# Sparse attention over a paged cache: which pages are loaded first, by which engine, and when the second key scores run

### What does this kernel compute?

```python
def sparse_attend(q, kg, vg, valid):
    logits = jnp.einsum('bqhd,bqkhd->bqhk', q.astype(F32), kg.astype(F32)) * DH_A ** -0.5
    logits = jnp.where(valid[:, :, None, :], logits, -jnp.inf)
    p = jax.nn.softmax(logits, axis=-1)
    return jnp.einsum('bqhk,bqkhd->bqhd', p, vg.astype(F32))

def dsa_sample(q, k, v, qi, ki, wi, ck, cv, cki, page_table):
    ...
    isc = indexer_scores(qi, ki_all, wi)
    ...
    vals, sel = lax.top_k(isc, topk)
    ...
    kg = jnp.where(is_past, ck[phys, off].astype(k.dtype), gather_rows(k, new_i))
    vg = jnp.where(is_past, cv[phys, off].astype(v.dtype), gather_rows(v, new_i))
    return sparse_attend(q, kg, vg, jnp.isfinite(vals))
```

### What was edited?

The key pages of six sequences now take all six slots first; only sequences 6 and 7 are loaded into slots used before. The values of sequences 0 and 1 are sent by GpSimd, into slots 5 and 2, once the first group's keys are used; SyncE sends the other values. The first chunk of the second group's key scores now runs behind head 7's products and ahead of head 8's, the second chunk and the new keys after the heads; the second group's three chunks lie in banks 5, 6, 7 as before and the first group's in 6, 7, 5. ScalarE copies the first group's scores out behind head 5 rather than behind head 8. A key slot in pieces is multiplied in two parts per chunk. The sort's portions are one step smaller at heads 4, 5 and 6 and three larger at head 7.

```diff
-STEPS = (4, 8, 20, 29, 32, 35, SORTED + 2, SORTED + 5, SORTED + 9)
+STEPS = (4, 8, 20, 29, 31, 33, 35, SORTED + 5, SORTED + 9)
...
+KEY_BANKS = ((6, 7, 5), (5, 6, 7))
...
-        KEY_SLOTS = (0, 1, 2, 3, 0, 1, 2, 3)
-        KEY_LOADS = (1, 1, 1, 1, 2, 2, 2, 2)
-        VALUE_SLOTS = (4, 5, 0, 1, 2, 3, 4, 5)
-        VALUE_LOADS = (1, 1, 3, 3, 3, 3, 2, 2)
+        KEY_SLOTS = (0, 5, 2, 1, 4, 3, 0, 1)
+        KEY_LOADS = (1, 1, 1, 1, 1, 1, 2, 2)
+        VALUE_SLOTS = (5, 2, 0, 1, 3, 4, 5, 2)
+        VALUE_LOADS = (2, 2, 3, 3, 2, 2)
+        HALF_LANDED = (2, 5)
...
+        def key_parts(slot, ch):
+
+            def by_page(a):
+                return a.rearrange("p (j h n) -> p j h n", h=HP, n=P)
+
+            if slot == 5:
+                return [(0, 512, by_page(eight_pages[:, 4 * ch:4 * ch + 4].rearrange("p j n -> p (j n)")))]
+            if slot < 4:
+                return [(0, 512, by_page(slots[slot][:, 2048 * ch:2048 * ch + 2048]))]
+            if ch == 0:
+                return [(0, 384, by_page(spare[:, PIECES[0]:PIECES[2] + 512])), (384, 128, by_page(spare[:, PIECES[3]:PIECES[3] + 512]))]
+            return [(0, 256, by_page(spare[:, PIECES[4]:PIECES[5] + 512])), (256, 256, by_page(two_pages[:, :]))]
...
-            idx.read_numbers(sp, c, 2, 3)
+            idx.read_numbers(sp, c, 4)
             sp.wait_ge(c.pair_done, first + npairs)
             load("cache_k", 0, KEY_SLOTS[0])
-            load("cache_v", 1, VALUE_SLOTS[1])
-            load("cache_v", 0, VALUE_SLOTS[0], range(3, NPG))
+            load("cache_k", 1, KEY_SLOTS[1])
+            load("cache_k", 4, KEY_SLOTS[4], range(3, NPG))
             rk.shift_store(sp)
-            idx.read_numbers(sp, c, 4, 5)
+            idx.read_numbers(sp, c, 2, 3)
+            idx.read_numbers(sp, c, 5)
...
-            load("cache_k", 1, KEY_SLOTS[1])
+            load("cache_k", 3, KEY_SLOTS[3])
             rk.mask_load(sp)
             for u in range(4):
                 sp.wait_ge(S["is_sum"], 3 * u + 2)
-                load("cache_k", 2 + u // 2, KEY_SLOTS[2 + u // 2], range(4 * (u % 2), 4 * (u % 2) + 4))
+                b = 2 if u < 2 else 5
+                load("cache_k", b, KEY_SLOTS[b], range(4 * (u % 2), 4 * (u % 2) + 4))
             sp.wait_ge(S["is_used"], 12)
-            load("cache_v", 0, VALUE_SLOTS[0], range(3))
+            load("cache_k", 4, KEY_SLOTS[4], range(3))
...
             for u in range(2):
                 sp.wait_ge(S["kv_used"], 2 + 2 * u)
-                for b in range(4, 8):
+                for b in (6, 7):
                     load("cache_k", b, KEY_SLOTS[b], range(4 * u, 4 * u + 4))
...
+            pool.wait_ge(S["pool_moved"], 128)
+            for b in (0, 1):
+                for j in range(NPG):
+                    page = pool.value_load(table[0:1, bass.ds(b * NPG + j, 1)], min_val=0, max_val=c.n_pool - 1)
+                    if j == 0:
+                        pool.wait_ge(S["kv_used"], 4)
+                    pool.dma_start(page_of(VALUE_SLOTS[b], j),
+                                   c.ins["cache_v"][bass.ds(page, 1)].rearrange("a p n -> (a p) n")).then_inc(S["pool_moved"], 16)
             rk.zeros(pool)
...
-            def key_scores(g):
+            def key_scores(g, ch):
+
+                four = range(4 * g, 4 * g + 4)
+                c0, w = CHUNKS[ch]
...
+                if ch == 0:
+                    for b in four:
+                        pe.wait_ge(kv_landed[KEY_SLOTS[b]], 128 * KEY_LOADS[b])
+                out = B[KEY_BANKS[g][ch]]
+                for h in range(HP):
+                    for b in four:
+                        parts = [(o, n, a[:, :, h]) for o, n, a in key_parts(KEY_SLOTS[b], ch)] if ch < 2 else [(0, w, k[:, h, TP:NT])]
+                        for o, n, rhs in parts:
+                            mm = pe.matmul(out[32 * (b % 4):32 * (b % 4) + 32, o:o + n], qz[:, b, h], rhs, start=(h == 0 and o == 0), stop=(g == 0 and h == HP - 1),
+                                           skip_group_check=(g == 1))
...
                 if h == 2:
-                    key_scores(0)
+                    for ch in range(3):
+                        key_scores(0, ch)
+                if h == 6:
+                    key_scores(1, 0)
             probs_out(7)
             values(6)
             values(7)
             rk.decay_products(pe)
-            key_scores(1)
-
+            key_scores(1, 1)
+            rk.decays_taken(pe)
+            rk.rate_products(pe)
+            key_scores(1, 2)
+            rk.rates_taken(pe)
             pe.wait_ge(S["ms_done"], 1)
-            rk.rates_taken(pe)
...
                 if h >= 1:
                     pt_out(act, h - 1)
+                if h == 4:
+                    keys_out(0)
             norm(7)
             pt_out(act, 7)
-            keys_out(0)
             rk.decay_inputs(act)
```

More of the change, by code:

```diff
@@ L1626, in dsa_stage @@
         "ip_sum", "ip_rel", "ip_acc", "is_sum", "is_rel", "is_used", "is_out",
-        "tp_max", "tp_rep", "mp_done", "q_moved", "ts_max", "ms_done",
+        "tp_max", "tp_rep", "mp_done", "pool_moved", "ts_max", "ms_done",
         "sp_sum", "ri_done", "nb_done", "sp_exp", "pn_done", "pt_sum", "pt_out", "op_sum", "op_out",
@@ L1709, in load_halves @@
                     for e in range(2):
-                        load(src, b + e, slots_of[b + e], range(4 * u, 4 * u + 4), 4 + u)
+                        load(src, b + e, slots_of[b + e], range(4 * u, 4 * u + 4), HALF_LANDED[u])
             send_pair_loop(c, sp, stream, RING, 3)
@@ L1776, in gpsimd @@
             for s in range(4):
-                pool.dma_start(iss[:, s * KS:(s + 1) * KS], iq[quarter(s), 0:KS]).then_inc(S["q_moved"], 16)
-                pool.dma_start(iss[:, PAST + s * 8:PAST + s * 8 + 8], iq[quarter(s), KS:QW]).then_inc(S["q_moved"], 16)
+                pool.dma_start(iss[:, s * KS:(s + 1) * KS], iq[quarter(s), 0:KS]).then_inc(S["pool_moved"], 16)
+                pool.dma_start(iss[:, PAST + s * 8:PAST + s * 8 + 8], iq[quarter(s), KS:QW]).then_inc(S["pool_moved"], 16)
+            pool.wait_ge(S["pool_moved"], 128)
[6 more added lines that the diff above has]
+                                   c.ins["cache_v"][bass.ds(page, 1)].rearrange("a p n -> (a p) n")).then_inc(S["pool_moved"], 16)
             rk.zeros(pool)
@@ L1871, in values @@
                 mm.then_inc(S["op_sum"], 1)
-            def key_scores(g):
-                if g == 0:
+            def key_scores(g, ch):
+                four = range(4 * g, 4 * g + 4)
+                c0, w = CHUNKS[ch]
+                if g == 0 and ch == 0:
                     pe.wait_ge(v_done, 3)
                     pe.wait_ge(S["qz_done"], 1)
+                if g == 0 and ch == 2:
                     pe.wait_ge(S["is_out"], 2)
-                else:
[L1880 to L1896, removed]
@@ new lines, in key_scores @@
+                if g == 1 and ch == 0:
+                    pe.wait_ge(S["ks_out"], 3)
+                if ch == 0:
[8 more added lines that the diff above has]
+                                           skip_group_check=(g == 1))
@@ L1898, in tensor @@
+                if ch < 2:
+                    mm.then_inc(S["kv_used"], 2)
+                else:
+                    mm.then_inc(S["ks_sum"], 4)
             for h in range(8):
@@ L1961, in pages_landed @@
                 for b in seqs:
-                    pe.wait_ge(kv_landed[VALUE_SLOTS[b]], 128 * VALUE_LOADS[b])
+                    if b < 2:
+                        pe.wait_ge(S["pool_moved"], 384)
+                    else:
+                        pe.wait_ge(kv_landed[VALUE_SLOTS[b]], 128 * VALUE_LOADS[b])
             weights_transposed(0)
@@ L1975, in tensor @@
             rk.key_norms(pe)
-            pe.wait_ge(kv_landed[4], 256)
+            pe.wait_ge(kv_landed[HALF_LANDED[0]], 256)
             sample_values(range(4, 8), range(4))
-            pe.wait_ge(kv_landed[5], 256)
+            pe.wait_ge(kv_landed[HALF_LANDED[1]], 256)
             sample_values(range(4, 8), range(4, NPG + 1)).then_inc(S["kv_used"], 2)
@@ L2044, in keys_out @@
                     act.wait_ge(S["ks_sum"], 4 * g + 4)
-                    act.activation(sc[:, g, c0:c0 + w], B[5 + ch][:, 0:w], ACT.Copy).then_inc(S["ks_out"], 1)
+                    act.activation(sc[:, g, c0:c0 + w], B[KEY_BANKS[g][ch]][:, 0:w], ACT.Copy).then_inc(S["ks_out"], 1)
             def norm(h):
@@ L2218, in threshold @@
                 rk.all_mixed(dve)
-                dve.wait_ge(S["q_moved"], 128)
+                dve.wait_ge(S["pool_moved"], 128)
                 dve.max(newest[:, 0:8], iss[:, PAST:KEYS])
```

### What does the profiler show before the change?

How to read it: one execution, slowest core, us unless ns; L and a number is a source line. 1 busy time by engine, 2 the same in 40 slices (tenths; PEclk the granted TensorE clock), 3 DMA queues, 4 the chain that set the end, 5 groups by cost and what they waited for, 6 DMA issues and landing times.

```text
span 1444.3 us, 28367 instructions
## 1 busy us (share of the span) xinstructions
PE 1398.7 (97%) x11508; PEld 1288.7 (89%) x11508; DVE 1057.4 (73%) x1366; ACT 349.4 (24%) x670; POOL 353.8 (24%) x300
## 2 busy tenths in 40 slices
PE   9999999999988988999999999999999999999997
PEld 9999999996343987999999999999996669999996
DVE  6977686768877546797768697768677676887764
ACT  5111102002453434421110221110202455221100
POOL 0533212005400023453311253311200002543310
PEclk9999999999898999999999999999999879999998
DMA  8443542665787104644355344354261305444152
GB/s 324 169 155 113 193 164 89 223 218 171 272 292 284 55 3 179 226 152 169 116 186 201 139 157 164 117 189 169 89 215 65 145 34 226 174 152 170 53 171 79
DMA packets 63202, 233.40 MB, mean 162 GB/s; under 512 B 9019, under 2 KB 18816, under 8 KB 46204
## 3 DMA queue, kind: packets, MB, share of 16 engines
q1 hardware_dynamic: 50970, 224.82, 44.2%
q10 hardware_dynamic: 11554, 6.37, 1.5%
q0 software_dynamic: 576, 0.74, 0.2%
HBM read 225.67 MB, written 6.10 MB: 160 GB/s over the span
## 4 chain that ended last, share of the span: by engine, by line
PE 55%; DVE 2%; ACT 1%; DMA 1%; issue 1%; POOL 1%; DVEq 0%; ACTq 0%; POOLq 0%
PE psum L193 16%; PE psum L195 16%; PE psum L194 15%; PE psum L262 1%; PE psum L267 1%; PE psum L263 1%; DMA ring<-in_w_gu 1%; PE psum L393 0%; POOL ysq_ab_out L3097 0%; PE psum L389 0%; PE psum L386 0%; DMA ring<-in_w_cd 0%; PE psum L2942 0%; PE psum L2891 0%; PE psum L2822 0%
## 5 line engine op out<-in xcount | busy, mean ns | idle before, releaser
L193 PE MATMUL psum<-x_hi_r,pair_hi 128*128 128x288 f32 x1736 | 514.7, 296 | 3.0 <-PEq L123 2.2
L195 PE MATMUL psum<-x_hi_r,ring_r 128*128 128x288 f32 x1736 | 514.5, 296 | 0.0
L194 PE MATMUL psum<-x_lo_r,pair_hi 128*128 128x288 f32 x1608 | 474.8, 295 | 0.0
L188 DVE TENSOR_TENSOR ring_r<-ring,pair_hi 128x2048 fp32r<-128x2048 f32 (+1 forms) x129 | 336.2, 2608 | 26.8 <-ACT pair_hi L183 23.0
L193 PEld LDWEIGHTS psum<-x_hi_r,pair_hi 128*128 128x128 f32 x1736 | 328.1, 189 | 4.4 <-issue 3.2
L195 PEld LDWEIGHTS psum<-x_hi_r,ring_r 128*128 128x128 f32 x1736 | 327.7, 189 | 0.0
L194 PEld LDWEIGHTS psum<-x_lo_r,pair_hi 128*128 128x128 f32 x1608 | 303.5, 189 | 0.0
L193 PE MATMUL psum<-hidden_hi_r,down_hi 128*128 128x288 f32 x704 | 208.4, 296 | 0.0
L194 PE MATMUL psum<-hidden_r,down_hi 128*128 128x288 f32 x704 | 207.7, 295 | 0.0
L195 PE MATMUL psum<-hidden_hi_r,down_r 128*128 128x288 f32 x704 | 207.0, 294 | 0.0
L744 POOL TENSOR_TENSOR hidden<-silu,up 128x288 f32 x88 | 126.5, 1438 | 147.9 <-ACT silu L662 145.3
(11 more groups left out here) (562 smaller groups left out, 1866.6 us busy)
## 6 DMA issues: line engine op xcount, KB each, us to landing
ring<-in_w_gu SPq DMA_DIRECT2D x87, 1024.0 KB, 4.9
down<-in_w_down SPq DMA_DIRECT2D x64, 704.0 KB, 4.2
ring<-in_w_ab SPq DMA_DIRECT2D x18, 1024.0 KB, 5.2
ring<-in_w_cd SPq DMA_DIRECT2D x12, 1024.0 KB, 5.9
ring<-in_cache_k SPq DMA_DIRECT2D x32, 256.0 KB, 4.5
index_keys<-in_cache_k SPq DMA_DIRECT2D x32, 256.0 KB, 5.7
index_keys<-in_cache_i ACTq DMA_DIRECT2D x64, 64.0 KB, 2.7
eight_pages_ds<-in_cache_v SPq DMA_DIRECT2D x16, 256.0 KB, 6.6
```

The source lines that it names most:

```text
L188: return eng.tensor_tensor(lo, a, hi.bitcast(F32), ALU.subtract)
L193: pe.matmul(out, w_hi, x_hi, start=start, stop=False)
L194: pe.matmul(out, w_hi, x_lo, start=False, stop=False)
L195: return pe.matmul(out, w_lo, x_hi, start=False, stop=stop)
```

### How fast was the old version?

| | |
|---|---|
| time, median of 3 runs | 1447.81 us |
| lowest and highest | 1439.43 and 1448.03 us |
| the profiled execution's own time | 1446.08 us |
| its span in the trace | 1444.3 us |
| TensorE busy (PE) | 1398.7 us, 97% |
| TensorE weight loads (PEld) | 1288.7 us, 89% |
| VectorE busy (DVE) | 1057.4 us, 73% |
| ScalarE busy (ACT) | 349.4 us, 24% |
| GpSimd busy (POOL) | 353.8 us, 24% |
| DMA | 233.40 MB, mean 162 GB/s |

### What did the forecast say?

TensorE and VectorE were taken to set the pace in turn: head 8's delay spends the mask product's 2.6 us lead, so the change sums to 0 us, 2 us either way; forecast 1446.5 us, range 1438 to 1453.

### Did it help?

Slower: a run takes 0.96% more time than it did.

| | before | changed |
|---|---|---|
| time, median of 12 runs | 1442.64 us | 1456.09 us |
| lowest and highest | 1437.88 and 1448.28 us | 1451.37 and 1464.62 us |
| the profiled execution's own time and span | 1446.08 and 1444.3 us | 1457.78 and 1456.1 us |
| ratio, 95% interval | | 1.0096 [1.0077, 1.0115] |

The change makes the kernel 1% slower, some 13 us. With twelve runs the median of before is lower than the one of three runs shown ahead; the ratio is taken from all of them. This ratio, like those of the experiments, is estimated from all the runs of both kernels, so it isn't exactly the quotient of the two medians.

What follows compares the result with a forecast made beforehand.

Steps and rivals of the forecast that it cites:

- the sum: At the product spreading the selection mask: its 2.6 us lead over VectorE's selection is spent, net 0 us, 2 us either way.
- 2 us either way for key pages that share the DMA engines with GpSimd's values: Uncertainty on the 0 us forecast change at the mask product; it also covered the score copies ScalarE makes between heads.
- the chunk's own 3.6 us: Chunk ahead of head 8: delays that head by about 3.6 us, less some 1 us saved by lighter sorting, to about 413.8 us.
- Halving the late key loads: At the second group's key scores: fewer late key loads remove the 0.3 us wait for pages.
- The chain by VectorE: From head 8's scores to the finished selection: VectorE needs 14.8 us, giving 428.6 us, where the mask product starts before the change.
- TensorE and VectorE meet: At the mask product: TensorE's 2.6 us lag behind the selection is spent, so the selection is ready at 428.6 us.
- The way to the slower side: GpSimd's 16 value pages: at 4 us issuing each, the last lands some 22 us late, for 1468 us; over 1% slower 0.07.

### Why was the prediction wrong?

The prediction was no change, 1446.5 us within 1438 to 1453; measured were 1456.09 us, 1% more than the 1442.64 us of before over twelve runs.

**The main cause.** TensorE stood idle for 7.31 us ahead of the eighth prompt head, because GpSimd's 16 value pages shared the DMA engines with the key pages of sequences 6 and 7, which the chunk of key scores put in front of that head needs; and its clock, at half speed after idle times, made the next products longer. With GpSimd's values alone sent later, once the chunk is done, the wait vanished and the loss fell from 0.96% to 0.30% (1446.94 us); with the same values sent by SyncE behind the keys, it fell to 0.22% (1445.89 us), with an interval that holds no change.

**What the 13 us are made of.** The product that spreads the selection mask to the sequences slipped from 428.64 to 441.89 us. Beside the run with the later values, where it starts at 429.52 us, the changed kernel has 7.31 us of waiting for pages, and the same work at a lower clock: the first chunk 5.39 us rather than 3.61, the eighth head and the last heads' values 7.31 rather than 6.63, the decay products behind them (of the layer's recurrence) 4.13 rather than 2.13, the second chunk 5.53 rather than 3.61. That is 1.78 + 0.68 + 2.00 + 1.92 = 6.4 us for the clock. From 7.3 + 6.4 goes off the wait for the selection that only the other run has, 1.93 us, against 0.20 us here for ScalarE; 0.4 us of offset ahead of the chunk make up the rest of the 12.4 us.

**The step that failed** is one term of the sum: "2 us either way for key pages that share the DMA engines with GpSimd's values", and for ScalarE's copies. The pages measured 7.31 us of waiting, and the lower clock behind it some 6.4 us more. The prediction named the sharing, and sized it without asking what a queue is left with. It also charged the move of the chunk ahead of the eighth head with the chunk's own 3.6 us alone, and didn't ask whether its pages are there when TensorE now comes to it, at 409.4 us rather than 419 us. Between 408 and 416 us the key queue got 1.08 MB, where it alone had moved 3.08 MB in the kernel before. The keys of two sequences are 16 pages of 256 KB, 4.2 MB, or 11 us at 386 GB/s; with GpSimd's values sent later the last of them landed at 408.3 us, ahead of the chunk at 409.0 us. At the shared rate it landed at 416.6 us, only some 2 us before all four sequences' keys were there in the kernel before (a wait of 0.30 us at 419.07 us). Halving the late key loads gave little, since as many bytes of values were put in their place. And no term had a price for what an idle TensorE does to its clock, which nearly doubled the loss.

**What held.** The chain by VectorE was read rightly: from the eighth head's scores to the finished selection 14.8 us were forecast, and 14.85 us measured, and with GpSimd's values sent later the selection was ready at 429.37 us, where 428.6 us were forecast. So without the contention the chunk in front of the head gains nothing, as the sum said. That run was still 0.30% slower than before, and its rows show a loss that fits: the selection comes after TensorE, TensorE waits 1.93 us for it, and the six mask products take 6.8 us rather than 4.2 us, at a clock of 0.79 and then 0.50. The forecast had TensorE and VectorE meet, and didn't price the small wait when they just miss.

**What did not happen.** The way to the slower side that the prediction named, GpSimd issuing too slowly for the values, is refuted: it issued a page each 1.16 us, the last at 414.65 us, and no product waited for a value.

**Neither part alone decides.** With the chunk back behind the heads and the sort's portions of before, GpSimd sending as early as in the changed kernel, the last key page came as late and no loss could be told from noise: 1445.15 us, 1.0011 [0.9991, 1.0032]. So the sharing showed no cost of its own where it made TensorE wait only 0.20 us. With the chunk alone put back, 0.57% stayed (1449.65 us), without any wait for a page: the longer sort portion at head 7, laid out to lie beside the chunk, held up head 8 by 2 us, TensorE waited 1.01 and 2.58 us, and its clock was at 0.50 from 417 to 426 us.

What stays open: the two profiled executions differ by 14.3 us where the stage's output is normalized (585.06 and 599.36 us) and by 11.8 us at the end; how the second layer gets back 2.5 us was not followed. The 13.45 us between the medians lie between the two.

### What carries over to other kernels?

Before a second queue is set to work, ask which load already on its way somebody will wait for first: loads on one queue can be sent in the order in which they are needed, while two queues share the engines, and here what was urgent paid for what was early (1.08 MB of keys in 8 us rather than 3.08 MB). Work that is moved ahead of an in-order engine's critical step brings its own waits along, so its data must be shown to be there at the new time, at the shared rate. And price an idle stretch of TensorE with the lower clock behind it: here 7.3 us of waiting cost another 6.4 us.

### What did the runs show of the hardware?

The two queues did not share by bytes. From 404 to 414 us, with pages of both under way, GpSimd's queue moved 712 packets (of all sizes) and SyncE's 845, but 2.32 MB and 1.54 MB: a mean of 3.3 KB a packet against 1.8 KB. At equal bytes GpSimd's packets would have been little over half of SyncE's; they were 84%. So the share was nearer to turns by packet than to equal bytes, and the queue with the larger packets got 60% of the bytes. From 408 to 416 us it got 2.02 of 3.1 MB with 617 packets against 602; that near equality is partly chance, as in the last 2 us SyncE's queue had less left to send (99 packets against 180). The Trainium skill (DMA: Bandwidth & Descriptors, "Queues, rings and completion order") says that each engine goes round-robin between the queues at packet granularity. The counts lean that way but don't test it: its packet can hold several descriptors, and the profile doesn't show which of its packets make up one.

The clock's second fall was not expected either. In the changed kernel the wait for the eighth head's probabilities was 1.81 us, as in the kernel before, where the clock stayed at 1.00; in the changed kernel it was 0.71 from 426 to 429 us and 0.50 from 429 to 435 us, though TensorE was busy again from 427 us on. The same idle time, a few us after the clock had come back from the first wait, went with products that took 4.6 us more (0.68 + 2.00 + 1.92) in one kernel and none in the other. The trace shows that it happened, not why.
